# Weight blocks of a hybrid decoder step fetched with transfers of 4096 columns instead of 2048

**Profile.** One profiled execution on the slowest core, in us unless ns is written; L12 is line 12 of the kernel. 1 busy time (PEld: TensorE's weight loads), 2 busy tenths in 40 slices (PEclk: granted clock), 3 DMA queues, 4 the chain that ended last, 5 costly groups with the idle time before them and its releaser, 6 DMA issues.

```text
span 2524.6 us, 37840 instructions; the slowest of 8 cores (2497.3 to 2524.6 us)
## 1 busy us (share of the span) xinstructions
PE 2450.8 (97%) x14012; PEld 1284.1 (51%) x14012; DVE 1051.8 (42%) x2054; ACT 685.1 (27%) x1330; POOL 151.1 (6%) x285
## 2 busy tenths in 40 slices
PE   5999999999999999999999999999999999999997
PEld 3455454544555555555544555455545554554553
DVE  5425353535454232222233644534533453445357
ACT  5444444532212212000023522022202220220233
POOL 0000000000000000000000000000000000000000
PEclk9999999999999999999999999999999999999998
DMA  9414544445776565633253333332244224433334
GB/s 233 95 34 93 134 102 134 91 111 125 179 191 168 150 167 139 155 59 66 51 147 67 55 63 72 67 67 51 47 76 84 51 48 78 81 70 67 67 70 160
DMA packets 85461, 250.38 MB, mean 99 GB/s; under 512 B 8180, under 2 KB 10340, under 8 KB 82694
## 3 DMA queue, kind: packets, MB, share of 16 engines
q0 software_dynamic: 40464, 144.79, 32.5%
q1 hardware_dynamic: 44808, 103.08, 12.4%
HBM read 345.72 MB, written 46.52 MB: 155 GB/s over the span
## 4 chain that ended last, share of the span: by engine, by line
PE 93%; ACT 2%; DMA 2%; DVE 2%; issue 2%; SPq 0%; DVEq 0%; ACTq 0%
PE ps L915 87%; DMA a_S<-sgla 1%; PE ps L1102 1%; PE ps L1095 1%; DMA a_xb<-xo 1%; PE ps L1071 1%; PE ps L928 1%; PE ps L1082 1%; ACT L1224 1%; ACT a_Ao L1224 0%; PE ps L941 0%; PE ps L1079 0%; PE ps L1183 0%; DVE a_nT L1493 0%; DVE a_zx L1493 0%
## 5 line engine op out<-in xcount | busy, mean ns | idle before, releaser
L915 PE MATMUL ps<-a_nT,ring 128*128 128x406 bf16 (+3 forms) x4224 | 757.7, 337 | 1.9 <-ACT a_ogT L1224 1.4
L915 PE MATMUL ps<-a_n2T,ring 128*128 128x406 bf16 (+1 forms) x4224 | 727.6, 334 | 0.0
L915 PEld LDWEIGHTS ps<-a_nT,ring 128*128 128x128 bf16 x4224 | 407.0, 98 | 332.0 <-issue 25.2
L915 PEld LDWEIGHTS ps<-a_n2T,ring 128*128 128x128 bf16 x4224 | 408.5, 97 | 318.1 <-issue 1.6
L915 PE MATMUL ps<-ring,a_actb 128*128 128x512 bf16 (+1 forms) x1728 | 358.4, 380 | 0.0
L2107 POOL DMA_DIRECT2D ring<-wflat x280 | 150.2, 545 | 2287.8 <-PE ps L915 2236.7
L915 PEld LDWEIGHTS ps<-ring,a_actb 128*128 128x128 bf16 (+1 forms) x1728 | 159.2, 99 | 198.2 <-issue 13.4
L1493 DVE TENSOR_TENSOR a_z<-a_z,ps 128x512 f32<-128x512 f32 x216 | 147.4, 687 | 247.9 <-PE ps L915 246.2
L1496 DVE TENSOR_SCALAR a_gc<-a_gte,sb_cst 128x404 f32<-128x404 f32 (+3 forms) x176 | 66.8, 380 | 368.4 <-ACT a_gte L1224 368.2
L1224 ACT ACTIVATE a_asb<-ps 128x406 bf16<-128x406 f32 (+1 forms) x132 | 66.9, 507 | 516.8 <-PE ps L915 516.8
L1499 DVE SCALAR_TENSOR_TENSOR a_gc<-a_gte,sb_cst,a_gc 128x404 f32<-128x404 f32 (+3 forms) x352 | 188.5, 535 | 37.7 <-DVE a_gc L1496 0.9
(11 more groups left out here) (128 smaller groups left out, 1405.6 us busy)
## 6 DMA issues: line engine op xcount, KB each, us to landing
ring<-wflat POOLq DMA_DIRECT2D x272, 512.0 KB, 7.4
a_S<-sgla SPq DMA_DIRECT2D x64, 512.0 KB, 5.8
o_glas<-a_S SPq DMA_DIRECT2D x64, 512.0 KB, 3.6
a_xb<-xo SPq DMA_DIRECT2D x9, 1024.0 KB, 11.5
a_z<-xo SPq DMA_DIRECT2D x9, 1024.0 KB, 16.5
y<-a_z SPq DMA_DIRECT2D x18, 512.0 KB, 3.1
o_glap<-a_U SPq DMA_DIRECT2D x4, 512.0 KB, 2.8
ring<-wflat POOLq DMA_DIRECT2D x8, 256.0 KB, 8.7
```

Of the source, the lines that this page charges most:

```text
L915: ins = pe.matmul(ps[p0:p0 + M, b, 0:N], lhsT=lhs(kc), rhs=rhs(kc), start=kc < split, stop=kc >= kcn - split)
```

**Old kernel.**

- time, median of 3 runs: 2525.39 us (2523.3 to 2527.14)
- profiled execution, its time: 2525.72 us
- its span (slowest core, core 4): 2524.6 us
- spans of cores 0, 2, 4, 6 (role a): 2521.3, 2520.2, 2524.6, 2517.3 us
- spans of cores 1, 3, 5, 7 (role b): 2501.8, 2497.3, 2504.4, 2500.0 us
- granted TensorE clock, mean of core 4: 0.993
- busy: PE, VectorE, ScalarE, GpSimd: 97%, 42%, 27%, 6%
- transfers of GpSimd's queue: share of the 16 DMA engines: 32.5%, 144.79 MB in 40464 packets
- transfers of the queues of the hardware: share: 12.4%, 103.08 MB in 44808 packets

**Task.**

```python
def layer(x, conv_prev, gla_prev, ffn_prev, chunk, ...):
    n = rmsnorm(x, norm_mix_g)
    proj = n @ w_in                                   # 2048 -> IN_COLS
    cb, cc, ch, q, k, v, g, a_lr, gate_a, gate_b = jnp.split(proj, SPLIT_POINTS, axis=-1)
    uc, conv_new = causal_dwconv(cc * ch, conv_prev, conv_mix_w)
    y_a = (cb * uc) @ w_conv_out
    logg = jax.nn.log_sigmoid((a_lr @ w_gate_up + b_gate)) / GATE_TAU
    o, S = gla_chunked(q * GLA_DK ** -0.5, k, v, logg, gla_prev, chunk)   # 4 heads
    y_b = (rmsnorm(o, gla_norm_g) * jax.nn.silu(g)) @ w_gla_out
    h = x + (jax.nn.sigmoid(gate_a) * y_a + jax.nn.sigmoid(gate_b) * y_b) @ w_o
    a, gt = jnp.split(rmsnorm(h, norm_ffn_g) @ w_ffn_up, 2, axis=-1)
    gc, ffn_new = causal_dwconv(gt, ffn_prev, ffn_conv_w)
    return h + (jax.nn.silu(gc + ffn_conv_b) * a) @ w_ffn_down, conv_new, S, ffn_new
```

**Patch.** One weight transfer covers up to 4096 columns, a whole slot, instead of 2048. A block of 256 channels then comes in one transfer and a block of 512 channels in two; the counts that the semaphores wait for follow. Bytes, slots, order and the conditions under which a block is fetched stay.

```diff
@@ pool_program
         src = C.wflat[P.offs[i]:P.offs[i] + 128 * n].rearrange("(p n) -> p n", p=128)
-        for c0 in range(0, n, 2048):
-            c1 = min(n, c0 + 2048)
+        for c0 in range(0, n, SLOT):
+            c1 = min(n, c0 + SLOT)
             pool.dma_start(out=C.ring[:, s * SLOT + c0:s * SLOT + c1], in_=src[:, c0:c1]).then_inc(S.w[s], 16)
@@ Counts.__init__
         for (_, _, kcn, _, ncol), slots in zip(P.pl, P.slots):
-            seen[slots[0]] += 16 * (-(-kcn * ncol // 2048))
+            seen[slots[0]] += 16 * (-(-kcn * ncol // SLOT))
             self.ring_at.append(seen[slots[0]])
```

**Outcome.** Change in run time: +0.42%.

The kernel got slower. Before it took 2524.24 us (median of 7 runs beside it), after 2535.18 us; the ratio is 1.0042, with a 95% interval of 1.0032 to 1.0052, which is 10.6 us. In this ratio and in those of the experiments, executions in which one die shows a lower granted clock than the other are left out; for one experiment too few were left for a ratio, so its two times are given instead, and in another one such execution stayed in and is named there.

What follows compares the result with a forecast made beforehand. TensorE, busy for 97% of the span, was taken to set the end. Losses of 2 to 3 us at the start and about 1 us at the states, less 1 to 2 us back, were summed to +1 us: 2526 us, range 2519 to 2535.

Steps and rivals of the forecast that it cites:

- the sum: Whole kernel: losses at the start and state loads, less 1 to 2 us given back, make +1 us, 2526 us.
- the side that had a chance of 0.23: Whole kernel: the change makes it slower by over 0.2%; chance 0.23.
- the steady stretch has nothing to gain: FFN: 96 matmuls per block take 16.5 us, half a block lands in 7.4 us, so nothing to shorten.
- fewer issues on GpSimd: GpSimd: about 140 of 280 issues of 545 ns go, some 75 us, none of it on the chain.
- longer rows hold up the other queue: DMA engines: weight rows become twice as long, and the other queue's transfers may stand behind them.
- The start, priced at 2 to 3 us: First tile of x, 17.28 us of the chain, comes 10 to 20% later beside the first weight block: 2 to 3 us lost.
- The state loads, priced at about 1 us: Among the heads, where one carried-state load shows with 12.82 us on the chain: about 1 us lost.
- The prediction's own way to the slower side: Longer rows hold up x and carried states by half, 17.28 and 12.82 becoming 26 and 19 us; end near 2540 us.
- The 1 to 2 us that earlier weights should give back: Whole kernel: earlier weights and fewer issues give about 1 to 2 us back.

**Why the prediction was right in its mechanism and wrong in its size.**

**The main cause.** The kernel became 10.6 us slower, and 7.8 us of that (mean of the four even cores, which end last) go in one stretch of 35 us, because one load of a carried state, issued on SyncE's queue 0.28 us after the first of two weight transfers, shares the DMA engines with weight rows twice as long in transfers twice as large. On core 4 it lands after 18.3 us instead of 12.8, TensorE waits 8.28 us for it instead of 2.79, and more of the matmuls behind the wait run at the lower granted clock. With only the two weight blocks fetched at that moment put back to 2048 columns, on the even cores, the kernel took 1.0002 times the kernel before (0.9993 to 1.0012). About half of the loss comes with the length of the rows: with rows of 4096 columns but transfers as many and as small as before, six of seven executions took 2530.5 to 2532.3 us, 5.5 us above the kernel before. The rest goes with the size of the transfers.

**The forecast as a whole**: 2526 us, within the noise as the likeliest case, was too low: the sum had +1 us, and 10.6 came. The measured 2535.18 us lies at the upper edge of the range of 2519 to 2535 us, on the side that had a chance of 0.23; that the range reaches so far is owed to its width and not to the sum. Point by point:

**That the steady stretch has nothing to gain** was right. The FFN's weight matmuls took 727.6 us before and after. The page "DMA: Bandwidth & Descriptors" of the Trainium skill, section "Rules for kernel authors", asks for 1 MiB or more in a DMA for the most bandwidth and for many small transfers to be put together. Here transfers grew from 512 to 1024 KB as written, the DMA engines' share for weights went only from 32.5% to 32.0% of the span, and on the even cores no wait of TensorE in either kernel was for a weight transfer.

**That fewer issues on GpSimd are worth nothing by themselves** was right: they fell from 150.2 to 76.0 us. With the 144 issues kept and only the rows cut back to 2048 columns the kernel took 0.9993 times the time of before (0.9983 to 1.0003), so the halved issues gave nothing that can be measured.

**That longer rows hold up the other queue** was right, and is about half of the mechanism. With as many and as small transfers as before, but rows of 4096 on 64 partitions, the state load took 16.5 us on core 4 instead of 12.8, and the kernel lost 5.5 us in six of seven executions. The row counts show how the queues share once the stream is under way: weight rows and SyncE's rows start at 40 and 43 in a us with rows of 2048 columns, at 23 and 25 with rows of 4096. The same page, section "Queues, rings and completion order", says that a DMA engine goes round the queues that have work, a packet at a time; the equal counts agree with taking turns, and the records don't show at which grain the turns change. An estimate from the rows: the load is 256 rows of 2 KB, 16 for each of the 16 engines; 16 turns, each 624 less 322 ns longer, make 4.8 us. With the rows alone lengthened the load became 3.7 us later, with the change 5.5. What the turns don't cover is the beginning of the stream: in the kernel after SyncE's queue started only 7 rows in a us there, beside 11 weight rows of 1.1 us. The prediction spoke of the rows and not of the size of the transfer.

**The start, priced at 2 to 3 us**, fits: the even cores were 2.3 us behind at 120 us, with the tile of x landing after 20.05 instead of 17.28 us on core 4. Whether it lasts to the end wasn't tested by itself; the kernel with only the two blocks put back was still 1.5 us behind at 120 us and level at the end, within its interval.

**The state loads, priced at about 1 us**, is the step that failed. The term measured 7.8 us. I took 10 to 20% of the time of x and of the load, as if all loads were slowed alike; of 12.82 us that would even have been 1.3 to 2.6 us, and the middles of my own terms add up to +2 us and not to +1. The loads weren't slowed alike: the median of the 64 loads went from 5.8 to 5.7 us on core 4, and their mean from 6.54 to 6.64. A load that is issued well after the weights waits for nearly all of them in either kernel (13.9 us before and 13.4 after, 290 us into the span on core 4), and one with no weights beside it takes 3.4 to 6.8 us in both. Only the one issued together with the weights, whose rows were served in the middle of the stream, is moved towards its end. And it is one for which TensorE already waited, 2.8 us on core 4, so that every further us counts in full. The prediction's own way to the slower side, with the load at 19 us, described this case; its 2540 us was too much because it also took the start to lose by half.

**That the clock has a part** wasn't in the prediction. In the 20 us from 425 us on, core 4's mean granted clock was 0.91 before, 0.74 after and 1.00 with the two blocks put back. Adding the parts on core 4: 5.5 us of wait, and the 48 matmuls that follow take 11.12 instead of 10.10 us, 1.0 us; together 6.5 of the 6.7 us that this core loses between 410 and 445 us. Over the four even cores the wait grows by 5.9 us and these matmuls by 1.7, of 7.8.

**The 1 to 2 us that earlier weights should give back** came only where they don't count. The odd cores, which end some 20 us before the even ones, each waited once for a weight transfer, 2.3 to 3.1 us before and at most 0.9 after. On core 4 the first weight block was complete 23.1 us into the span instead of 24.4, but the tile of x beside it landed at 25.5 us instead of 22.8, and TensorE waits there for tokens made from x (its longest wait for a_nT grew from 7.6 to 13.8 us).

**What stays open.** Why larger transfers hold up the load beyond the length of their rows: with rows of 4096 in transfers half as large the load took 16.1 to 16.5 us on the even cores, against 17.4 to 18.3 after, and the row counts show that the difference arises at the beginning of the stream, but not why its rows are slower there. And turns don't explain the kernel with 144 issues and rows of 2048: there the weights' first rows started later, three quarters of the load's rows went ahead of them, and while the first weight transfer ran SyncE's queue started 2 rows in a us beside 46.

**What to carry to other kernels.**

Where two DMA queues work at once, count rows, not only bytes: here doubling the row of a bulk stream cut the rows that a small urgent load got meanwhile from 43 to 25 in a us, and putting two transfers into one held it up further at the beginning of the stream. Before enlarging prefetch transfers, look on the chain of waits for loads of another queue, and ask of each whether it is issued together with the bulk transfers: that one pays, and the median of all loads will not show it. Shorter rows are no remedy by themselves: with rows of 1024 columns the load took 4.8 us, but the first weight block was complete 28.9 us into the span instead of 24.4 and the chain went through the next load, 2524.66 and 2524.21 us in all.

**What the runs showed of the hardware that was not expected.**

- A weight row of 1024, 2048 and 4096 columns took 172, 322 and 624 ns (688, 644 and 624 ns for 4096 columns), so the weights as a whole move little faster in longer rows, and the queue beside them started 63, 43 and 25 rows in a us once the stream was under way.
- While the first weight transfer of a whole slot in rows of 2048 streamed, SyncE's queue started 2 rows in a us beside 46 weight rows; the equal counts came only afterwards.
- TensorE idle for 8.28 us in one piece fell to the lower granted clock while it still waited and stayed there for some 6 us of matmuls; over the four even cores a wait longer by 5.9 us cost 7.6 us. After short waits it differs: in the kernel before none of this followed 0.95 to 2.17 us, and under 4 us followed 2.79; with the two blocks put back none followed 2.56 us on core 4, and under 4 us followed 2.12 on core 2. The long wait cost more than its length.
